# Stick-breaking attention: two key blocks share one round of sums and one exponential, and the gated product moves to GpSimd

**Profiler page.** The page is one execution under the profiler, slowest core; times in us unless marked ns, Lnnn a source line. Parts: engine busy times, 40 slices in busy tenths (PEclk is TensorE's granted clock), DMA queues, the critical chain, the costliest instruction groups (busy, mean ns, idle before and its releaser), DMA issues.

```text
span 2561.5 us, 47491 instructions; the slowest of 8 cores (2550.0 to 2561.5 us)
## 1 busy us (share of the span) xinstructions
PE 2324.4 (91%) x13424; PEld 956.1 (37%) x13424; DVE 1940.4 (76%) x2854; ACT 1955.5 (76%) x2721; POOL 375.5 (15%) x355
## 2 busy tenths in 40 slices
PE   5888599999757889999899879998999999999999
PEld 2444244454412333333333323333333333333444
DVE  4888475865878778987988888889878887888432
ACT  5656477677667779799889887988899889899262
POOL 3567321222500000000000000000000000000010
PEclk9989799999758999999999999999999999999999
DMA  8851223324323976356426542654365366356483
GB/s 200 199 138 50 89 88 116 103 93 105 108 85 120 171 156 128 123 128 128 113 94 126 128 95 89 126 123 121 97 120 102 120 150 118 89 115 105 142 140 83
DMA packets 142586, 302.58 MB, mean 118 GB/s; under 512 B 32640, under 2 KB 71680, under 8 KB 140288
## 3 DMA queue, kind: packets, MB, share of 16 engines
q0 software_dynamic: 34432, 104.35, 25.4%
q1 hardware_dynamic: 107904, 195.21, 23.9%
HBM read 336.73 MB, written 67.11 MB: 158 GB/s over the span
## 4 chain that ended last, share of the span: by engine, by line
PE 70%; DVE 8%; DMA 7%; issue 7%; ACT 5%; POOL 2%; DVEq 0%; POOLq 0%; SPq 0%; another core or an unknown queue 0%; ACTq 0%
PE pb L1020 20%; PE pb L1034 12%; PE pb L597 6%; PE pb L945 6%; PE pb L974 5%; PE pb L960 4%; PE pb L958 4%; PE pb L575 3%; PE pb L998 3%; PE pb L541 2%; DMA oa<-osb 2%; POOL t L399 1%; DMA W<-w_in 1%; PE pb L248 1%; PE pb L544 1%
## 5 line engine op out<-in xcount | busy, mean ns | idle before, releaser
L1020 PE MATMUL pb<-h2T,ring 128*128 128x512 bf16 x2816 | 678.7, 382 | 13.7 <-DMA ring<-wgu 8.7
L1066 ACT ACTIVATE E<-pb 128x1024 bf16<-128x1024 f32 (+1 forms) x576 | 562.1, 976 | 109.1 <-PE pb L945 93.1
L1020 PEld LDWEIGHTS pb<-h2T,ring 128*128 128x128 bf16 x2816 | 253.2, 98 | 356.0 <-issue 98.4
L1180 DVE TENSOR_TENSOR E<-E,X 128x2048 bf16<-128x2048 bf16 x256 | 312.8, 1222 | 55.3 <-ACT X L1077 53.5
L1077 ACT ACTIVATE X<-pb 128x1024 bf16<-128x1024 f32 (+1 forms) x288 | 281.4, 977 | 86.4 <-PE pb L960 80.2
L696 POOL DMA_DIRECT2D ring<-wgu x176 | 93.3, 530 | 1708.7 <-PE pb L1020 1696.5
L1034 PE MATMUL pb<-Wd,actT 128*128 128x512 bf16 x1408 | 334.5, 381 | 6.8 <-DVE actT L1229 6.8
L1071 ACT ACTIVATE sp<-sp 128x1024 bf16<-128x1024 bf16 (+1 forms) x288 | 291.1, 1014 | 6.2 <-DVE sp L1170 5.4
L945 PE MATMUL pb<-q,kv 64*128 64x512 bf16 (+1 forms) x1152 | 225.3, 386 | 44.7 <-ACT E L1066 31.2
L1143 DVE TENSOR_SCALAR E<-E 128x2048 bf16<-128x2048 bf16 (+1 forms) x288 | 190.1, 660 | 53.8 <-ACT E L1066 53.3
L643 ACT ACTIVATE P<-pb 128x1024 bf16<-128x1024 f32 (+1 forms) x192 | 173.1, 934 | 72.7 <-PE pb L575 57.0
(11 more groups left out here) (97 smaller groups left out, 3280.4 us busy)
## 6 DMA issues: line engine op xcount, KB each, us to landing
ring<-wgu POOLq DMA_DIRECT2D x176, 512.0 KB, 5.6
kv<-kv SPq DMA_DIRECT2D x144, 256.0 KB, 3.1
xs<-x SPq DMA_DIRECT2D x32, 512.0 KB, 6.9
xr<-x SPq DMA_DIRECT2D x32, 512.0 KB, 4.3
x<-xr SPq DMA_DIRECT2D x32, 512.0 KB, 3.0
xy<-x SPq DMA_DIRECT2D x32, 512.0 KB, 3.7
out<-xy SPq DMA_DIRECT2D x32, 512.0 KB, 2.9
hT_d<-hT SPq DMA_DIRECT2D x8, 1024.0 KB, 5.9
```

The costliest lines, as they stand in the source:

```text
L1020: m = e.matmul(K.banks[MIX.bank[(kind, n)]], lhsT=K.ring[n % 3][:, c, sl(1 if up else 0, 128)], rhs=K.h2T[t % 2][:, c, :], start=(c == 0), ...
L1066: e.activation(out=K.E[i % 4][:, par, :, seen(i)], in_=K.pb[0][:].rearrange("p (h t) -> p h t", h=2)[:, :, seen(i)], func=AF.Exp).then_inc ...
L1180: a = e.tensor_tensor(out=ei[:].rearrange("p r h t -> p r (h t)"), in0=ei[:].rearrange("p r h t -> p r (h t)"), in1=K.X[n % 2][:].rearrang ...
```

**Starting point.**

| | before |
|---|---|
| median of 3 runs | 2563.25 us |
| the runs | 2563.25, 2827.85, 2562.27 us |
| profiled execution, its own time | 2563.05 us |
| its span on the slowest core | 2561.5 us |
| spans of all cores | 2550.0 to 2561.5 us |
| TensorE busy over the span | 2324.4 us (91%) |
| VectorE busy | 1940.4 us (76%) |
| ScalarE busy | 1955.5 us (76%) |
| GpSimd busy | 375.5 us (15%) |
| mean granted TensorE clock, per core | 0.952 to 0.960 |

**Task.**

```python
def _stick_breaking(q, k, v):
    """A[t,s] = beta[t,s] * prod_{s<j<t} (1 - beta[t,j]), beta = sigmoid(q.k/sqrt(d)), s < t."""
    def one_block(args):
        z = jnp.einsum('bhqd,bhkd->bhqk', qblk, k) * scale
        log_beta = jax.nn.log_sigmoid(z)
        log_keep = jnp.where(causal, jax.nn.log_sigmoid(-z), 0.0)
        suffix = lax.cumsum(log_keep, axis=3, reverse=True) - log_keep
        a = jnp.where(causal, jnp.exp(log_beta + suffix), 0.0)
        return jnp.einsum('bhqk,bhkd->bhqd', a, v)

# the layer: x is (8, 4096, 1024) float32, 8 + 8 heads of 64, d_ff = 2816
h = _rmsnorm(x, attn_norm_w)
proj = h @ w_in                          # q, k, v of both head groups
o_dil = _dilated_attention(...)          # group A: three dilated windows
o_sb = _stick_breaking(...)              # group B
x = x + concat(_rmsnorm(o_dil), _rmsnorm(o_sb)) @ w_out
h = _rmsnorm(x, ffn_norm_w)
x = x + (silu(h @ w_gate) * (h @ w_up)) @ w_down
```

**Change tried.** Off the diagonal two consecutive steps (blocks J and J-1, together 512 keys) become one round, and a lane then holds four neighbouring keys. On the diagonal (J >= 2G) a step stays a round by itself. The logarithms of the two steps are added on VectorE (su), so that C and X run once for both: 176 rounds, of which 112 are shared. The two keys of the first step need one more factor, since X then also holds the two of the second: GpSimd adds 1 to the later step's product (un), VectorE multiplies it by X (xn), and the first step's A uses that. Keys and values are stored apart in DRAM, in an order that fits both. E has six buffers in place of four; the feed-forward input h2T and the attention output oa have one in place of two. The product of the gated feed-forward (a) moves from VectorE to GpSimd, between whose weight loads it is placed. The priorities and two durations of the placing model are changed too.

```diff
+ROUNDS = [(i,) if J >= 2 * G else (i, i + 1) for i, (G, p, J) in enumerate(STEPS) if J >= 2 * G or J % 2]
+ROUND_OF = {i: m for m, steps in enumerate(ROUNDS) for i in steps}
+SHARED = [m for m, steps in enumerate(ROUNDS) if len(steps) == 2]
...
+def later(i):
+    return i + 1 < NSTEP and ROUND_OF[i] == ROUND_OF[i + 1]
+def shared(i):
+    m = ROUND_OF[i]
+    return SHARED.index(m) if len(ROUNDS[m]) == 2 else None
+def freed_g(i):
+    if i < 0 or shared(i) is None:
+        return ("L", i)
+    return ("su", shared(i)) if later(i) else ("A", i - 1)
...
@@ placing model @@
+                un.append((("un", k), 2.0, [("L", i)]))
+                su.append((("su", k), 0.69, [("L", i)]))
+            C.append((("C", m), full(i, 0.95, 0.5), [("L", i) if k is None else ("su", k), ("X", m - 1)]))
+                A.append((("xn", k), 0.69, [("X", m), ("un", k)]))
+                A.append((("A", i - 1), 1.25, [("xn", k)]))
...
-            f2a.append((("h2t", n), 1.05, [("tr", n), ("u", NFC * (t - 1) - 1)]))
+            f2a.append((("h2t", n), 1.05, [("tr", n), ("u", NFC * t - 1)]))
...
+            f1q.append((("a", n), 2.0, [("t", n), ("si", n)] + ([("dn", 8 * t - 1)] if fc == 0 else [])))
...
-    return {"PE": [z, C, V, ss, gu], "ACT": [X, f2a, f1a, E, L], "DVE": [A, f2d, f1d, oc, pre],
+    return {"PE": [C, V, z, gu, ss], "ACT": [X, f2a, f1a, E, L], "DVE": [A, su, f2d, f1d, oc, pre], "POOL": [un, f1p, f1q],
...
-    {"g": 2, "u": 2, "dn": 6}, {"g": (0, 6.5)})
+    {"g": 2, "u": 2, "dn": 6}, {"g": (0, 5.0)})
...
@@ TensorE @@
+        if shared(i) is None:
+            lo = J % 2 * 256 + par
+            keys = slice(lo, lo + 255, 2)
+        else:
+            lo = J % 2 * 2 + par
+            keys = slice(lo, lo + 509, 4)
...
-    def sums(i):
+    def sums(n):
+        i = ROUNDS[n][-1]
...
-            m = e.matmul(K.banks[2 + h][:, seen(i)], lhsT=K.tri[:], rhs=K.sp[i % 3][:, h, seen(i)], start=first,
+            m = e.matmul(K.banks[2 + h][:, seen(i)], lhsT=K.tri[:], rhs=K.sp[n % 3][:, h, seen(i)], start=first,
...
@@ VectorE @@
+        elif kind == "su":
+            m = SHARED[n]
+            i = ROUNDS[m][0]
+            e.wait_ge(K.s_L, i + 2)
+            e.tensor_tensor(out=K.sp[m % 3][:], in0=K.sp[m % 3][:], in1=K.gt[i % 4][:], op=ALU.add).then_inc(K.s_su, 1)
+        elif kind == "xn":
+            m = SHARED[n]
+            g = K.gt[ROUNDS[m][1] % 4]
+            e.wait_ge(K.s_X, m + 1)
+            e.wait_ge(K.s_un, n + 1)
+            e.tensor_tensor(out=g[:], in0=g[:], in1=K.X[m % 2][:], op=ALU.mult).then_inc(K.s_xn, 1)
...
-            e.tensor_tensor(out=K.actT[:, fc, :], in0=K.tu[n % 3][:], in1=K.sg[n % 3][:], op=ALU.mult).then_inc(K.s_a, 1)
...
@@ GpSimd @@
+    for kind, n in MIX.turns["POOL"]:
+        if kind == "rg":
+            if n >= 3:
+                pool_weights(e, K, n)
...
+        elif kind == "un":
+            i = ROUNDS[SHARED[n]][1]
+            g = K.gt[i % 4]
+            e.wait_ge(K.s_L, i + 1)
+            e.tensor_scalar(out=g[:], in0=g[:], scalar1=1.0, scalar2=None, op0=ALU.add).then_inc(K.s_un, 1)
+        else:
+            t, fc = n // NFC, n % NFC
+            e.wait_ge(K.s_t, n + 1)
+            e.wait_ge(K.s_si, n + 1)
+            if fc == 0 and t:
+                e.wait_ge(K.s_dn, 8 * t)
+            e.tensor_tensor(out=K.actT[:, fc, :], in0=K.tu[n % 3][:], in1=K.sg[n % 3][:], op=ALU.mult).then_inc(K.s_a, 1)
...
@@ buffers @@
-        K.h2T = sbs(t, "h2T", 2, [128, 8, 512], BF16)
+        K.h2T = sbs(t, "h2T", 1, [128, 8, 512], BF16)
...
-        K.oa = sbs(t, "oa", 2, [128, 8, 512], BF16)
+        K.oa = sbs(t, "oa", 1, [128, 8, 512], BF16)
...
-        K.E = sbs(t, "E", 4, [128, 2, 2, 512], BF16)
+        K.E = sbs(t, "E", 6, [128, 2, 2, 512], BF16)
+        K.gt = sbs(t, "gt", 4, [128, 2, 512], BF16)
```

More of the change, by code:

```diff
@@ L723, in sp_keys @@
         e.wait_ge(K.s_O, chunk_end(n - 4) + 1)
-    e.dma_start(out=K.kv[n % 4][:], in_=K.kv_d[p, c]).then_inc(K.s_kv[n % 4], 16)
+    e.dma_start(out=K.kv[n % 4][:, 0:512], in_=K.k_d[p, c]).then_inc(K.s_kv[n % 4], 16)
+    if c == G:
+        src = K.v_d[p, c].rearrange("(b l j) e -> l b (j e)", b=2, j=2)
+        dst = K.kv[n % 4][:, 512:1024].rearrange("l (b x) -> l b x", b=2)
+    else:
+        src = K.v_d[p, c].rearrange("(l j) e -> l (j e)", j=4)
+        dst = K.kv[n % 4][:, 512:1024]
+    e.dma_start(out=dst, in_=src).then_inc(K.s_kv[n % 4], 16)
 def sp_queries(e, K, n):
@@ L814, in full @@
         return short if seen(i).start else long
-    z, C, V, E, L, X, pre, A, oc, kv, q, os = ([] for _ in range(12))
+    z, C, V, E, L, X, pre, su, un, A, oc, kv, q, os = ([] for _ in range(14))
     for i, (G, p, J) in enumerate(STEPS):
@@ L821, in mix_streams @@
             z.append((("z", k), full(i, 0.33, 0.2), [("E", k - 1), ("kv", ch), ("q", seg)]))
-            E.append((("E", k), full(i, 0.95, 0.55), [("z", k), ("V", i - 4)]))
+            E.append((("E", k), full(i, 0.95, 0.55), [("z", k), ("V", i - 6)]))
         pre.append((("cl", i), full(i, 0.68, 0.36) + (0.84 if J >= 2 * G else 0), [("E", 2 * i), ("E", 2 * i + 1)]))
@@ L825, in mix_streams @@
         pre.append((("F", i), full(i, 0.69, 0.4), [("u1", i)]))
[L826 to L830, removed]
+        pre.append((("G", i), full(i, 0.69, 0.4), [("F", i), freed_g(i - 4)]))
+        m, k = ROUND_OF[i], shared(i)
+        L.append((("L", i), full(i, 1.0, 0.57), [("G", i)] + ([] if later(i) else [("C", m - 2)])))
+        if not later(i):
+            if k is not None:
+                un.append((("un", k), 2.0, [("L", i)]))
+                su.append((("su", k), 0.69, [("L", i)]))
+            C.append((("C", m), full(i, 0.95, 0.5), [("L", i) if k is None else ("su", k), ("X", m - 1)]))
+            X.append((("X", m), full(i, 0.95, 0.55), [("C", m), ("A", ROUNDS[m - 2][-1] if m >= 2 else -1)]))
+            if k is not None:
+                A.append((("xn", k), 0.69, [("X", m), ("un", k)]))
+                A.append((("A", i - 1), 1.25, [("xn", k)]))
+            A.append((("A", i), full(i, 1.25, 0.8), [("X", m)]))
         V.append((("V", i), full(i, 0.6, 0.4), [("A", i)] + ([("oc", seg - 1)] if J == 2 * G + 1 else [])))
@@ L841, in mix_streams @@
     ss, tr, f2a, f2d, oa, xl, xo = ([] for _ in range(7))
-    gu, f1a, f1d, yl, st = ([] for _ in range(5))
+    gu, f1a, f1d, f1p, f1q, yl, st = ([] for _ in range(7))
     for t in range(8):
-        oa.append((("oa", t), 6.0, [("os", 4 * t + k) for k in range(4)] + [("op", 16 * t - 17)]))
+        oa.append((("oa", t), 6.0, [("os", 4 * t + k) for k in range(4)] + [("op", 16 * t - 1)]))
         for g in range(2):
@@ L974, in values @@
                 m = e.matmul(K.banks[4][sl(h, 64), seen(i)], lhsT=K.kv[ch % 4][:, lo:lo + 64],
-                             rhs=K.E[i % 4][:, par, h, seen(i)], start=(first and par == 0), stop=(J == 0 and par == 1),
+                             rhs=K.E[i % 6][:, par, h, seen(i)], start=(first and par == 0), stop=(J == 0 and par == 1),
                              skip_group_check=True)
@@ L1020, in gate_up @@
             m = e.matmul(K.banks[MIX.bank[(kind, n)]], lhsT=K.ring[n % 3][:, c, sl(1 if up else 0, 128)],
-                         rhs=K.h2T[t % 2][:, c, :], start=(c == 0), stop=(c == 7))
+                         rhs=K.h2T[0][:, c, :], start=(c == 0), stop=(c == 7))
         if part == len(PARTS[kind]) - 2:
@@ L1063, in act_mix @@
             e.wait_ge(K.s_z, n + 1)
-            if i >= 4:
-                e.wait_ge(K.s_O, i - 3)
-            e.activation(out=K.E[i % 4][:, par, :, seen(i)],
+            if i >= 6:
+                e.wait_ge(K.s_O, i - 5)
+            e.activation(out=K.E[i % 6][:, par, :, seen(i)],
                          in_=K.pb[0][:].rearrange("p (h t) -> p h t", h=2)[:, :, seen(i)],
@@ L1069, in act_mix @@
         elif kind == "L":
+            w = seen(n)
+            g = K.gt[n % 4]
+            m = ROUND_OF[n]
             e.wait_ge(K.s_G, n + 1)
-            e.activation(out=K.sp[n % 3][:, :, seen(n)], in_=K.sp[n % 3][:, :, seen(n)], func=AF.Ln, bias=1.0,
-                         scale=1.0).then_inc(K.s_L, 1)
+            if not later(n) and m >= 2:
+                e.wait_ge(K.s_C, m - 1)
+            to = g if later(n) else K.sp[m % 3]
+            e.activation(out=to[:, :, w], in_=g[:, :, w], func=AF.Ln, bias=1.0, scale=1.0).then_inc(K.s_L, 1)
         elif kind == "X":
+            w = seen(ROUNDS[n][-1])
             e.wait_ge(K.s_C, n + 1)
             if n >= 2:
-                e.wait_ge(K.s_A, n - 1)
-            e.activation(out=K.X[n % 2][:, :, seen(n)],
-                         in_=K.pb[1][:].rearrange("p (h t) -> p h t", h=2)[:, :, seen(n)],
+                e.wait_ge(K.s_A, ROUNDS[n - 2][-1] + 1)
+            e.activation(out=K.X[n % 2][:, :, w], in_=K.pb[1][:].rearrange("p (h t) -> p h t", h=2)[:, :, w],
                          func=AF.Exp, scale=-1.0).then_inc(K.s_X, 1)
@@ L1108, in act_mix @@
             e.wait_ge(K.s_trf, n + 1)
```

(50 more changed lines are left out.)

55 lines of the change are left out of this document (24 added, 31 removed).

**Predicted.** The prediction took TensorE to bound the kernel from about 900 us: 2563 - 88 (TensorE work saved) + 30 (GpSimd beside VectorE, single buffers) = 2505 us, 8 times in 10 between 2455 and 2590 us.

**Effect.** The kernel now needs 6.7% more time.

The changed kernel takes 2739.98 us (median; 2735.12 us in the profiled execution) against 2563.25 us: ratio 1.067, 95% interval 1.0651 to 1.0689, 6.7% slower. The range given ended at 2590 us. In some executions the cores of one die or of both ran longer at a lower clock; ratios and intervals compare the other executions, and where too few of those are left the profiled one is given.

A forecast was written before the change was run, and what follows sets the result against it.

The forecast's parts named there:

- Step one: Mixed attention and feed-forward stage from about 900 us: TensorE sets the pace, so all its saved time shortens the kernel.
- The 88 us: TensorE time saved in the mixed stage by removing 448 matmuls at 0.196 us each; alone it would give 2475 us.
- Step two: VectorE in the mixed stage: 120 us of gated products leave, 155 us of new operations come, 35 us more.
- The 115 us foreseen for ScalarE: ScalarE in the mixed stage: 112 exponentials of 1,024 ns fall away, 115 us less work.
- Step three: Mixed stage: 30 us charged for GpSimd computing beside VectorE and for single buffers of feed-forward input and attention output.
- The loss of VectorE: VectorE in the mixed stage: some 60 to 130 us lost to GpSimd computing beside it.
- GpSimd's work: New GpSimd arithmetic in the mixed stage: 112 x 2.2 + 176 x 1.3, about 475 us.
- The price for VectorE: 1024-wide VectorE product: 691 ns in the mixed stage, 852 ns in the earlier stage where GpSimd multiplied too.
- the tail has slack for VectorE: Kernel's tail: VectorE busy for only 89 of 150 us, so the tail absorbs part of VectorE's loss.
- The prediction's own case for the other side: Mixed stage: GpSimd slows every VectorE operation by a fifth, TensorE waits, about 2630 us; slower by over 2% given 0.17.

**Why the prediction was wrong.**

**The main cause.** The kernel became 177 us slower because VectorE was made to wait for GpSimd. The +1 (112 times) and the gated product (176 times) now run on GpSimd beside VectorE's operations on 16-bit tiles in SBUF. With the same order of instructions and only these two GpSimd operations cut to 16 columns, the kernel took 2588.1 us in place of 2740.0: 152 us of the 177, with VectorE's busy time down from 2173 to 1970 us. It was not the result of GpSimd that was waited for: among the waits of the mixed stage of the changed kernel none of VectorE's is for a signal of GpSimd. And a form with all this arithmetic on VectorE, its 2100 us of busy time made of work alone, took 2674 us (one execution, order placed anew), as slow as the form with only the +1 cut to 16 columns, whose 2073 us were made partly of waiting (2671 us).

**How the lengthening looks.** The timeline of the changed kernel at 2533 us (start us, us, engine, line):

```profile
2533.00 3.57 POOL L1351 TENSOR_SCALAR gt<-gt 128x1024 bf16<-128x1024 bf16 x1 [10.01 <-ACT sp L1123]
2533.56 1.52 DVE L1222 TENSOR_TENSOR gt<-E 128x1024 bf16<-128x1024 bf16 x1
...
2535.01 0.68 DVE L1194 TENSOR_SCALAR E<-E 128x2048 bf16<-128x2048 bf16 x1
...
2535.86 0.99 DVE L1208 TENSOR_SCALAR u<-E 128x1024 bf16<-128x1024 bf16 x1 [0.17 <-DVE E L1194]
...
2536.96 0.69 DVE L1214 TENSOR_TENSOR E<-E,u 128x1024 bf16<-128x1024 bf16 x1
```

While the +1 runs, one product takes 1.52 us (0.69 alone), the next operation its normal 0.68 us, and the one after that 0.99 us (0.43 alone). And over all 112 (ns min/median/max):

```profile
L1228 DVE TENSOR_TENSOR sp<-sp,gt x112: 672/693/2010, 772.8 to 2553.3; 128x1024 bf16<-128x1024 bf16 x112
L1234 DVE TENSOR_TENSOR gt<-gt,X x112: 672/685/1741, 777.0 to 2557.4; 128x1024 bf16<-128x1024 bf16 x112
```

The median of both is normal, the maximum is not. A VectorE operation that meets a gated product on GpSimd gets going only some 0.14 us before that product's end (the last part has the counts). From 900 to 2560 us I took from each VectorE operation the median of its own kind away from GpSimd: 215 us of lengthening stand beside 256 GpSimd operations, 0.84 us for each (212 to 217 us on the eight cores). In the kernel before, where GpSimd computes nothing in that stretch, the same sum gives nothing; with both GpSimd operations cut to 16 columns it gives under 2 us beside 278 of them.

**Step one, that TensorE sets the pace and that all 88 us taken from it (448 matmuls at 0.196 us) lie on the path, failed.** It was read from TensorE being 93% busy from 1100 to 1300 us of the kernel before (186.4 of 200 us). With 512 matmuls of the sums left out of the kernel before (100 us of TensorE), the time fell by 1.05%, about 27 us. With the changed kernel's GpSimd operations and its two new VectorE operations cut to 16 columns, half the gate and up matmuls were left out as well: TensorE was busy for 240 us less and the ratio to the kernel before went from 1.0048 to 0.9912, 35 us. What sets the end is the end of the attention, and then the last tile of the feed-forward, which needs it. Read from the traces (start of VectorE's copy of a group's last attention output, and of its last addition to the output of a tile; groups of queries and tiles count from 0 to 7, and "GpSimd narrow" is the form with both GpSimd operations cut to 16 columns):

```
                                        attention ends (us)     end of tile (us)
                                        group 2   group 7       tile 6    tile 7
before                                   1013      2375          2437      2558
changed kernel                           1052      2562          2506      2730
changed, GpSimd narrow                   1041      2417          2362      2580
before, 512 matmuls left out             1015      2353          2415      2540
changed, narrow, half of gate and up     1030      2379          2327      2538
changed, narrow, down weights in pieces  1023      2402          2348      2568
```

From the end of the attention to the end are 183 us before and 168 us after. Before, TensorE filled that tail with the rest of tile 6; now tile 6 is done 56 us before the attention ends (and 55 us before it with GpSimd narrow), and at the end of the attention TensorE has nothing to do: the time taken from TensorE came back as idle time. From 2500 to 2620 us it is busy for 68.3 us:

```profile
2500.00:2620.00 120.00, 68.30 (x295) 25.83 (x294) 72.21 (x103) 50.09 (x66) 23.61 (x10) 0.72 0.20 61
```

The 88 us were not reached as busy time either: with GpSimd narrow TensorE was busy for 66 us less than before (2258.5 against 2324.4), in the changed kernel for 26 us less, with the same matmuls and a mean granted clock of 0.924 against 0.956 before.

**Step two, the work moved to and from VectorE, was right in size.** 35 us more were expected; with GpSimd narrow, VectorE's busy time was 1970 us, 29 us above the kernel before. The 115 us foreseen for ScalarE were 95 us in that form and 81 us in the changed kernel.

**Step three, the charge of 30 us for GpSimd beside VectorE (and for the single buffers), named the mechanism and was mis-sized.** The loss of VectorE was put at 60 to 130 us; it was 215 us. GpSimd's work was put at 475 us; it was 595 us (351 for the +1, 244 for the product), because the +1 took 3.1 us, not the 2.2 us of an earlier product of the same width. The price for VectorE was read off the dilated attention, where such a product took 852 ns on VectorE in place of 691. But that is a mean over 96 products of the kernel before, of which 81 took under 0.72 us and 11 over 1.0 us, and the longest 2.6 us; the same line of the kernel, with 48 narrower ones:

```profile
L670 DVE TENSOR_TENSOR P<-P,dm x144: 542/681/2615, 291.7 to 697.2; 128x1024 bf16<-128x1024 bf16 x96, 128x768 bf16<-128x768 bf16 x48
```

So it was not a fifth on each, but a long wait for the few that met a GpSimd operation, and such meetings grow with the number of GpSimd operations. And of this loss 30 us were charged, on the view that the tail has slack for VectorE. But a loss during the attention moves the attention's end, and the tail comes behind it. With VectorE busy for 2073, 2100 and 2173 us the kernel took 2671, 2674 and 2740 us: 0.66 to 0.80 us of time for each us above 1970. The prediction's own case for the other side (VectorE becomes the limit, TensorE waits for it, about 2630 us) had this path, but thought of a fifth on every operation. The product that reads PSUM was not longer at all (683 ns after, 688 before).

**The product's move brought nothing by itself.** With the gated product put on GpSimd in the kernel before, and nothing else of the change but its placing, the time stayed the same (ratio 1.0005): 120 us of work left VectorE, its other operations were longer by 98 us in sum, and its busy time was only 5 us lower. With all arithmetic taken off GpSimd and put on VectorE, the changed kernel still took 2674 us, since VectorE was then busy for 2100 us of its own work.

**What stays open.** With GpSimd narrow the kernel is 0.9% slower than before, though TensorE and ScalarE have less to do. VectorE's load is not the reason (104 us less of it moved the ratio from 1.0086 to 1.0048), and TensorE's hardly (see step one). A part is probably a standstill from 880 to 920 us, behind the load of the down weights: with that load in pieces the median was 12 us lower. By the end of group 2 the attention is 28 us behind the kernel before and at its end 42 us; with the load in pieces, 10 and 27 us. What paces it in between, the placed order or the chain of a shared round over four engines, was not told apart. The single buffers of the feed-forward input and the attention output, charged in the prediction, were not put back in any run; with GpSimd narrow, tiles 0 to 6 ended 39 to 145 us ahead of the kernel before, so the feed-forward was not held back by them to its cost.

**What to carry to other kernels.**

Before work is taken from the busiest engine, ask what waits for what at the end: here an engine busy for 93% of a stretch was filler, and the feed-forward simply finished earlier. An operation moved from VectorE to GpSimd is not free for VectorE when its other operations work on 16-bit tiles in SBUF: such an operation waits out the rest of a GpSimd product that it meets. Here each GpSimd operation took back 0.84 us on average in the changed kernel and 0.55 us where only the product had moved, against the 0.68 us that the moved one had cost. Two kernels that differ only in how wide a suspect operation is, in the same order, price its effect on its neighbours at once.

**What the runs showed of the hardware.**

A VectorE operation that meets a full-width GpSimd operation waits for a set moment in it. Take from the end of a lengthened VectorE operation what it takes alone, and what is left is the moment at which it got going. Of the 289 VectorE operations of the changed kernel that were longer by over 0.1 us (900 to 2560 us), 121 stood beside a gated product only; in 120 of these the moment was 0.12 to 0.15 us before the product's end. With only the product moved in the kernel before, this held for all 135, and in the dilated attention of the kernel before for the 19 beside one product of GpSimd. One of these, where VectorE started just behind GpSimd and waited for 1.93 us (start us, us):

```profile
587.45 2.23 POOL L711 TENSOR_TENSOR P<-P,dm 128x1024 bf16<-128x1024 bf16 x1 [6.50 <-ACT P L643]
587.62 2.62 DVE L670 TENSOR_TENSOR P<-P,dm 128x1024 bf16<-128x1024 bf16 x1
```

So what is lost is the rest of GpSimd's product, 0.8 us on average beside spans of 1.4 us, and not a share of a bandwidth. Of the 135 beside a +1 only (spans of 3.1 us), 34 got going at that same moment, 0.13 to 0.15 us before its end, and 92 earlier, 1.86 to 1.91 us before its end; in between another VectorE operation takes its normal time, as the one at 2535.01 us above. Cut to 16 columns, the same GpSimd operations left no lengthening.

The Trainium skill, page SBUF — State Buffer, section Who interferes with whom, says that VectorE and GpSimd share one pair of ports as an exclusive lock, and that a VectorE operation with at most one input in SBUF, outside the fast two-port modes, does not contend; the trace agrees: products with one input in PSUM kept 683 ns. The page also says that the loser blocks until the other's instruction is finished; beside GpSimd's products the traces agree, to 0.15 us, and beside the +1 they do so for 34 of 135 operations only. The Trainium skill, page Perfetto Trace Analysis, section GPSIMD Engine Instruction, warns that a GpSimd span in a profile is unreliable; that may be the difference for the +1, and no run here shows it.

TensorE's granted clock fell where TensorE waited: 0.72 of full clock in the stretch from 2500 to 2620 us of the changed kernel, after the feed-forward had run out of work, against 0.97 from 2300 to 2500 us and 0.98 from 2620 us on.
